# Query and key norms summed by column groups, with their scales folded into later factors

## The chip, the cores and the metric

The kernel runs on one core of one Trainium2 chip. The metric is the device time of one launch in microseconds (us), lower is better. The engines that the text names are TensorE (PE, its weight loads PEld), VectorE (DVE), ScalarE (ACT), GpSimd (POOL) and the queue that issues most transfers, SyncE (SP).

## The reference, cut to what matters

One inference step of a two-layer trunk over 512 prompt tokens and 8 sequences of 8 sample tokens, 576 tokens together, 1024 channels, in float32. Layer 0 mixes tokens by a gated delta rule with 8 heads of 128 channels, layer 1 by a diagonal state-space model; each is followed by a mixture of experts. The change lies in layer 0:

```python
qkv, conv_new = causal_short_conv(qkv, conv_buf, conv_w)      # four taps, then silu
q = l2norm(q.reshape(B, L, GDN_HEADS, GDN_DK)) * (GDN_DK ** -0.5)
k = l2norm(k.reshape(B, L, GDN_HEADS, GDN_DK))                # x * rsqrt(sum(x*x) + EPS)
beta = jax.nn.sigmoid(b_raw.astype(F32))
o, s_new = gated_delta_rule(q, k, v, g, beta, s0)
o = rmsnorm(o, o_norm) * jax.nn.silu(z.reshape(B, L, GDN_HEADS, GDN_DV).astype(F32))
```

In the delta rule each key appears as k times k beta, each value as v beta. A factor on one token's query scales that token's output, which the gated norm then divides by its own root mean square.

## The kernel before, in words

Tokens lie on the free axis: a block of 128 channels of q, k, v or z is 128 partitions by 576 columns. `PE` computes 32 such blocks `p0` to `p31` from the ring of weights (0 to 7 queries, 8 to 15 keys, 16 to 23 values, 24 to 31 z). Each engine has its own instruction stream, written out by hand, and runs it in order; semaphores are the only tie between them. The loop `for m in range(32)` stands in the streams of PE (L1333) and ACT (L1587), `for m in range(28)` in that of DVE (L1972), `for m in range(QKV)` in POOL's (L2459).

In turn m of this loop, for 2 <= m < 18:

- PE: projection `p{m}` (`project`, L834, 32 instructions), the norm sums `l{m-2}` of the head two blocks back (L1344: an all-ones matrix times the squares, so that every partition gets the sum of every column), the turn of an adaLN block (`adaln_turn`, L886), and the next adaLN block (`adaln`, L876, four column groups of 32 outputs).
- ACT: copies `p{m}` out of PSUM into `raw` (L1593), applies silu to block m-1 after its convolution (L1610), squares it (L1616), takes the square root of the sums `l{m-2}` (L1624), and copies the adaLN block (L1548). Each of silu and square root loads its function table.
- POOL: moves the few columns of history that the samples' convolution needs (L2466 to L2469).
- DVE: adds the adaLN bias (L1850), convolves block m from `raw` (prompt L1981 and L1983, samples L1985 and L1987), then takes the reciprocal of the root of head m-3 (L1995) and multiplies that head's 128 x 576 block by it (L1996).

The accumulators in PSUM are a ring of four buffers, `NACC = 4`, taken in PE's program order:

```python
def begin(name):
    n = state["n"]
    ...
    if n >= NACC:
        last = book["name", n - NACC]
        pe.wait_ge(reader(last), at("read:" + last))
```

So PE waits until the buffer's former content has been read. `reader` gives ACT for the stems listed in `READ_BY_SCALAR`, otherwise DVE. In the turns above four buffers are taken: `p`, `l`, `adaT`, `ada`. The adaLN blocks end with turn 19 (their last turn of an adaLN block is in turn 20).

In turn 19 PE also sums the log decays (`decay_totals`, L1317), which DVE reads in its turn 20. From turn 22 on the delta rule's tiles are prepared. Beta is used in `row_masks` (L1929), `CKBG` (L2015) and `value_rows` (L2086). After the delta rule, `osum` (L1365) sums the squares of the outputs by heads in rows, ACT takes the root (L1695), DVE the reciprocal (L2153), and PE spreads it over the channels again (`gains`, L1381).

Of the kernel before, what the change touches and what calls it, by code (L numbers as in the profile page):

```python
# [22 lines left out]
ALU = mybir.AluOpType  # L23
# [3 lines left out]
P = 128  # L27
# [6 lines left out]
H = 8  # L34
# [27 lines left out]
PI_LIM = 3.1415925  # L62
READ_BY_SCALAR = {"ssq", "ada", "l", "p", "X", "wT", "vn", "o", "sva", "oS", "osum", "u", "zt", "yg", "gg",
                  "tm", "baq", "rtq"}
# [75 lines left out]
def trunk(nc, d, o, book):  # L140
    units = ring_units()
    unit_no = {u: n for n, u in enumerate(units)}
    with ExitStack() as ctx:
# [3 lines left out]
        def sem(name):  # L147
            return ctx.enter_context(nc.semaphore(name))
# [87 lines left out]
        sq = [yflat[:, 1536 + T * i:1536 + T * (i + 1)] for i in range(2)]  # L236
        ln = [yflat[:, 2688 + T * i:2688 + T * (i + 1)] for i in range(2)]
        cs_in = extra[:, 0, 0:QKV * 24].rearrange("p (m b s) -> p m b s", b=NSEQ, s=3)
        cs_out = extra[:, 1, 0:QKV * 24].rearrange("p (m b s) -> p m b s", b=NSEQ, s=3)
        cp_out = extra[:, 1, 600:600 + QKV * 3].rearrange("p (m s) -> p m s", s=3)  # L240
        cw = extra[:, 1, 700:700 + QKV * CW].rearrange("p (m s) -> p m s", s=CW)
        BA, BB, BETA, GG, G1, G2, GCOL, GLAST, CKBG, CKDEC = range(10)

        s0v = [qkv[:, 8 * (h // 4):8 * (h // 4) + 8, P * (h % 4):P * (h % 4) + P] for h in range(H)]
# [118 lines left out]
        sample_input_ready = sem("sample_input_ready")  # L363
        l2_done = sem("l2_done")
        mod_ready = sem("mod_ready")
# [443 lines left out]
        def _(pe):  # L809
# [500 lines left out]
            def decay_totals():  # L1310

                pe.wait_ge(g_ready, at("gg"))
                ps = begin("G")
                for t, c0, n in tiles:
                    for b, mask in ((0, cst[0:n, tri(t), 0:n]),
                                    (1, ones[0:n, 0:n] if t < 4 else cst[0:n, ONES8, 0:n])):
                        mm = pe.matmul(ps[0:n, b, 8 * t:8 * t + 8], mask, gt[0:n, GG, t, :], start=True, stop=True,  # L1317
                                       skip_group_check=True)
                mm.then_inc(acc_full, 1)

# [12 lines left out]
            for m in range(32):  # L1333
                n = unit_no["w_in", 0, m // 2]
                w = weights(n).rearrange("p (m k c) -> p m k c", m=2, k=KD)
                project(f"p{m}", w[:, m % 2], hT)
                if m == 0:
                    narrow_turn("ba", ba_rows, 16)
                book["unit_read", n] = state["n"]
                if 2 <= m < 18:  # L1340
                    pe.wait_ge(l2_squares_ready, at(f"l2sq{m - 2}"))
                    ps = begin(f"l{m - 2}")
                    for b in range(2):
                        mm = pe.matmul(ps[:, b, 0:HT], ones[:, :], sq[m % 2][:, HT * b:HT * b + HT],  # L1344
                                       start=True, stop=True)
                    mm.then_inc(acc_full, 1)
                if 1 <= m <= N_LATE:
                    adaln_turn(*LATE[m - 1])
                if m < N_LATE:
                    adaln(*LATE[m])  # L1350
                if m == 19:
                    decay_totals()
                if m == 23:
                    pe.wait_ge(l2_done, at("l215"))
                if 23 <= m < 28:
                    products(m - 23)
                if 22 <= m < 27:
                    decay_sums(m - 22)
# [55 lines left out]
        def _(act):  # L1414
# [172 lines left out]
            for m in range(32):  # L1587
# [25 lines left out]
                if 1 <= m <= 16:  # L1613
# [4 lines left out]
                    act.wait_ge(l2_squares_ready, now(l2_squares_ready))  # L1618
                if 2 <= m < 18:
                    act.wait_ge(acc_full, filled(f"l{m - 2}"))  # L1620
                    if m >= 4:
                        act.wait_ge(l2_done, at(f"l2{m - 4}"))
                    is_q = m - 2 < 8
                    act.activation(halves(ln[m % 2]), tok(f"l{m - 2}"), ACT.Sqrt,  # L1624
                                         bias=small[:, 1:2] if is_q else small[:, 0:1],
                                         scale=float(P) if is_q else 1.0).then_inc(
                                             act_drained, up(act_drained, f"read:l{m - 2}"))
                    act.wait_ge(act_drained, now(act_drained))
# [40 lines left out]
            for t in range(4):  # L1669
# [10 lines left out]
                if t < 3:  # L1680
# [13 lines left out]
            act.wait_ge(acc_full, filled("osum"))  # L1694
            act.activation(rb[:, 0:HT // 2], buf("osum")[:, 0, 0:HT // 2], ACT.Sqrt, bias=small[:, 0:1],  # L1695
                           scale=1.0 / P).then_inc(act_drained, up(act_drained, "read:osum"))
            act.wait_ge(act_drained, now(act_drained))
# [76 lines left out]
        def _(dve):  # L1774
# [147 lines left out]
            for i in range(2):  # L1922
                step(dve.memset(raw[i][:, 0:3], 0.0))

            def row_masks(t):

                n = tiles[t][2]
                for k, mask, factor, label in ((AT, tri(t), GG, f"ru{t}"), (EX, IDENT, BETA, f"rub{t}")):
                    tt(um(k, t, n), bc(cst[0:n, mask, 0:n], 1, H), bc(gt[0:n, factor, t, :], 2, n), ALU.mult).then_inc(  # L1929
                        row_masks_ready, up(row_masks_ready, label))  # L1930
                    dve.wait_ge(row_masks_ready, now(row_masks_ready))

            def decay_diff(t):
# [38 lines left out]
            for m in range(28):  # L1972
# [20 lines left out]
                if 3 <= m < 19:  # L1993
                    dve.wait_ge(act_drained, at(f"read:l{m - 3}"))
                    step(dve.reciprocal(ln[(m - 3) % 2], ln[(m - 3) % 2]))  # L1995
                    tt(qkv[:, m - 3, :], qkv[:, m - 3, :], ln[(m - 3) % 2], ALU.mult).then_inc(  # L1996
                        l2_done, up(l2_done, f"l2{m - 3}"))
                    dve.wait_ge(l2_done, now(l2_done))
                if m == 20:
                    dve.wait_ge(acc_full, filled("G"))  # L2000
                    for b, dst in ((0, GCOL), (1, GLAST)):
                        step(dve.tensor_copy(gt[:, dst, 0:4, :],
                                             buf("G")[:, b, 0:32].rearrange("p (t h) -> p t h", t=4)))
                        ins = dve.tensor_copy(gt[0:TS, dst, 4, :], buf("G")[0:TS, b, 32:40])
                        if b:
                            ins.then_inc(dve_drained, up(dve_drained, "read:G"))
                            dve.wait_ge(dve_drained, now(dve_drained))
                        else:
                            step(ins)
                    tt(gt[:, G2], gt[:, GLAST], gt[:, GCOL], ALU.subtract).then_inc(  # L2010
                        log_decay_ready, up(log_decay_ready, "gcol"))
                    dve.wait_ge(log_decay_ready, now(log_decay_ready))
                if m == 21:
                    dve.wait_ge(decay_cols_ready, at("ecol"))
# [67 lines left out]
            def value_rows(t):  # L2082

                n = tiles[t][2]
                dve.wait_ge(acc_full, filled(f"vt{t}"))
                tt(ur(VB, t, n), flatbuf(f"vt{t}", H, P)[0:n], bc(gt[0:n, BETA, t, :], 2, P), ALU.mult).then_inc(  # L2086
                    dve_drained, up(dve_drained, f"read:vt{t}"))
# [53 lines left out]
            def sample_state(h):  # L2141
# [8 lines left out]
                dve.wait_ge(dve_drained, now(dve_drained))  # L2150

            dve.wait_ge(act_drained, at("read:osum"))
            dve.reciprocal(rb[:, 0:HT // 2], rb[:, 0:HT // 2]).then_inc(o_root_ready, 1)  # L2153
# [514 lines left out]
```

## Time and profile before

| | |
|---|---|
| time, median of 3 runs | 1490.29 us (1489.02 to 1490.43) |
| profiled execution | span of 1490.8 us, first to last instruction; no other time is recorded for it |
| PE busy | 1298.3 us, 87% |
| DVE busy | 639.8 us, 43% |
| ACT busy | 351.9 us, 24% |
| POOL busy | 145.7 us, 10% |
| HBM | 204 GB/s over the span |

Busy shares are means over stages that have different limits. The page also cuts the span into 40 slices of 37.3 us, with the busy share of each engine in tenths (9 is 90% or more) and the clock that was granted to TensorE in tenths of 2.4 GHz:

```profile
PE   5999999999998899549999669989999549999854
DVE  3668777586623435601111179874111601111107
ACT  3445454343111300401111062201001501111003
PEclk9899999999899899769999869969999869999986
DMA  8556656962122412569999462698312069999824
```

The loop described above begins in the second slice; turn 20 begins at 267.10 us, in the eighth. In the rows further down, a line of the time order gives start, duration, engine, line, operation, output <- inputs, partitions x columns and count, and in brackets the idle time of the engine before it and what ended that.

### The profile page before, as it was taken

To read this page: it belongs to the slowest core of one execution; us is meant where nothing else is said; L and a number is where in the kernel's file an instruction comes from. 1 tells how busy PE (TensorE), PEld (TensorE's weight loads), DVE (VectorE), ACT (ScalarE), POOL (GpSimd) and SP (SyncE) were. 2 spreads that over 40 slices of the span, in tenths; PEclk is the share of its full clock that TensorE was granted. 3 is DMA by queue.
4 is the path that set the end of the run, shared out by engine and by line. 5 is a ranking of instruction groups with operands and counts; after the bars stand their busy time and mean duration, and the time that the engine had idled before them with its cause. 6 is when DMAs were issued, how large, how long until landed. Compare 5 with 4: busy or idle time off the path is not lost. (4 is left out here: it accounts for less than half of the span.)

```text
span 1490.8 us, 22600 instructions
## 1 busy us (share of the span) xinstructions
PE 1298.3 (87%) x9262; PEld 1062.0 (71%) x9262; DVE 639.8 (43%) x1120; ACT 351.9 (24%) x451; POOL 145.7 (10%) x268
## 2 busy tenths in 40 slices
PE   5999999999998899549999669989999549999854
PEld 4787787777788777348887557887777348887734
DVE  3668777586623435601111179874111601111107
ACT  3445454343111300401111062201001501111003
POOL 0111121210000000083000110100000020000011
PEclk9899999999899899769999869969999869999986
DMA  8556656962122412569999462698312069999824
GB/s 343 222 217 275 245 205 257 367 251 59 44 45 73 156 29 65 197 231 392 359 354 357 159 254 59 118 191 242 113 57 75 12 229 341 353 360 351 301 91 149
DMA packets 113491, 305.50 MB, mean 205 GB/s; under 512 B 40512, under 2 KB 66880, under 8 KB 89600
## 3 DMA queue, kind: packets, MB, share of 16 engines
q1 hardware_dynamic: 107728, 282.31, 53.6%
q0 software_dynamic: 5680, 22.02, 4.2%
q8 instruction: 60, 0.98, 0.3%
q14 instruction: 23, 0.19, 0.0%
HBM read 241.07 MB, written 63.23 MB: 204 GB/s over the span
## 5 line engine op out<-in xcount | busy, mean ns | idle before, releaser
L834 PE MATMUL acc<-hT,ring 128*128 128x288 f32 x1280 | 322.0, 412 | 7.7 <-DVE hT L1802 7.7
L834 PEld LDWEIGHTS acc<-hT,ring 128*128 128x128 f32 x1280 | 243.6, 192 | 80.1 <-issue 15.2
L1139 PEld LDWEIGHTS acc<-zT,ring 128*128 128x128 f32 x2176 | 253.1, 195 | 20.3 <-issue 14.3
L1139 PE MATMUL acc<-zT,ring 128*128 128x128 f32 x2176 | 254.0, 279 | 4.6 <-ACT zT L1478 2.3
L1147 PE MATMUL acc<-ring,zT 128*128 128x512 f32 x272 | 124.9, 602 | 8.6 <-DVE zT L2250 2.9
L2250 DVE TENSOR_TENSOR zT<-zT,acc 128x256 f32<-128x256 f32 x32 | 13.5, 421 | 249.6 <-ACT zT L1483 249.6
L1147 PEld LDWEIGHTS acc<-ring,zT 128*128 128x128 f32 x272 | 48.9, 190 | 64.3 <-issue 62.1
L834 PE MATMUL acc<-yT,ring 128*128 128x288 f32 x384 | 93.3, 406 | 0.0
L2255 DVE COPY yT<-acc 128x1024 f32<-128x1024 f32 x32 | 39.2, 1225 | 124.8 <-PE acc L1147 124.8
L834 PEld LDWEIGHTS acc<-yT,ring 128*128 128x128 f32 x384 | 73.1, 190 | 20.0
L1483 ACT ACTIVATE zT<-acc 128x256 f32<-128x256 f32 x32 | 12.3, 384 | 316.4 <-PE acc L1139 316.4
L1130 PE MATMUL acc<-cst,yT 128*128 128x128 f32 x272 | 37.6, 284 | 52.4 <-DMA yT<-xs 52.4
L1130 PEld LDWEIGHTS acc<-cst,yT 128*128 128x128 f32 x272 | 32.5, 147 | 53.9 <-issue 50.5
L1395 PE MATMUL acc<-yT,ring 128*128 128x288 f32 x256 | 65.0, 417 | 0.3 <-issue 0.3
L1995 DVE RECIPROCAL yT<-yT 128x576 f32<-128x576 f32 x16 | 60.0, 3753 | 0.6
L1395 PEld LDWEIGHTS acc<-yT,ring 128*128 128x128 f32 x256 | 49.6, 195 | 14.6 <-issue 0.6
L1983 DVE SCALAR_TENSOR_TENSOR big<-yT,extra,big 128x512 f32<-128x512 f32 x72 | 54.1, 752 | 2.6
L2505 POOL DMA_INDIRECT xs<-big,row_of x20 | 19.1, 954 | 359.5 <-DVE row_of L2228 354.0
L2429 DVE TENSOR_TENSOR hT<-acc,extra 128x576 f32<-128x576 f32 x8 | 6.1, 758 | 110.9 <-ACT extra L1763 110.9
L876 PE MATMUL acc<-ring,zT 128*32 128x128 f32 x1536 | 49.4, 282 | 3.3 <-DMA ring<-in_w_mod_mix 3.3
L1203 PE MATMUL acc<-cst,big 128*128 128x128 f32 (+1 forms) x80 | 15.6, 362 | 37.5 <-DVE big L2287 37.5
L876 PEld LDWEIGHTS acc<-ring,zT 128*32 128x32 f32 x1536 | 41.7, 113 | 7.5 <-DMA ring<-in_w_mod_mix 3.3
(408 smaller groups left out, 1651.9 us busy)
## 6 DMA issues: line engine op xcount, KB each, us to landing
ring<-in_w SPq DMA_DIRECT2D x102, 1024.0 KB, 8.0
ring<-in_w_mod_mix SPq DMA_DIRECT2D x24, 1024.0 KB, 10.5
ring<-in_w_mod_ffn SPq DMA_DIRECT2D x24, 1024.0 KB, 8.7
yT<-xs SPq DMA_DIRECT2D x34, 512.0 KB, 8.4
ring<-in_w_in SPq DMA_DIRECT2D x16, 1024.0 KB, 12.5
ys<-yT SPq DMA_DIRECT2D x32, 512.0 KB, 8.0
xs<-S SPq DMA_DIRECT2D x3, 4096.0 KB, 34.3
ring<-in_glu SPq DMA_DIRECT2D x8, 1024.0 KB, 8.1
```

The costliest lines, as they stand in the source:

```text
L834: mm = pe.matmul(ps[:, b, 0:HT], w[:, k, :], rhs[:, k, HT * b:HT * b + HT], start=(k == 0), stop=(k == KD - 1))
L876: mm = pe.matmul(ps[B * g:B * g + B, 0, 0:P], c32[:, 4 * kh + k, :], w[:, k, P * g:P * g + P], start=(kh == 0 and k == 0), stop=(kh == 1 a ...
L1130: mm = pe.transpose(xt[:, k, :], x[:, P * k:P * (k + 1)], cst[:, IDENT, :])
L1139: mm = pe.matmul(acc[:, H_ACC, x, P * f:P * (f + 1)], wv[:, f, k, :], xt[:, k, :], start=(k == 0), stop=(k == KD - 1), skip_group_check=True)
L1147: mm = pe.matmul(y[:, b, :], hd[:, P * f:P * (f + 1)], w2[:, D * f + 512 * b:D * f + 512 * (b + 1)], start=(f == 0), stop=(f == 1))
L1203: mm = pe.transpose(out[:, k, :], otok[t % 2][0:n, P * k:P * (k + 1)], cst[0:n, IDENT, 0:n])
L1395: mm = pe.matmul(ps[:, b, 0:HT], w[:, m % 2, k, :], yT[:, k, HT * b:HT * b + HT], start=(k == 0), stop=(k == KD - 1))
L1983: step(stt(dst, raw[m % 2][:, j:j + SEQ], cw[:, m, j:j + 1], dst, ALU.mult, ALU.add))
L1995: step(dve.reciprocal(ln[(m - 3) % 2], ln[(m - 3) % 2]))
L2250: tt(hid[j], s1[j], acc[:, H_ACC, 1, 0:2 * P], ALU.mult).then_inc(hid_ready, 1)
L2255: dve.tensor_copy(yc[j], acc[:, Y_ACC + j].rearrange("p b c -> p (b c)")).then_inc(yc_ready, 1)
L2505: pool.indirect_dma_start(xs[:, :], bass.IndirectOffsetOnAxis(ap=row_of[0:n, k, t:t + 1], axis=0), htok[t][0:n, :], None).then_inc(scatter ...
```

## The change

The norm sums (`head_sums`) no longer go to all partitions. The columns of a head are cut into four groups, and each group's sums go to 32 partitions of its own: 4 x 144 columns for a query head; for a key head 4 x 128 prompt columns and, in the second bank, the 64 sample columns. DVE adds them to `q_sums` or `k_sums` with a mask that has a one in the row of that head (`head_sums_add`), so that all heads share one tile of rows. This takes the place of ACT's square root, and of DVE's reciprocal and multiplication, in the turn. The accumulators `l` are read by DVE, and `"l"` leaves `READ_BY_SCALAR`.

The query's scale is not applied to q. `q_sums` times `EPS * P` plus a constant is added to the mean squares of the output ahead of the gated norm's root, by an operation of DVE between `osum` and ACT's square root. For the keys, ACT takes one square root of all sums in turn 19, DVE one reciprocal, PE brings it from rows to tokens with two small matmuls at the end of `decay_totals`, which moves to turn 20, and DVE multiplies beta by it twice (`key_norm_factors`): once for the values, twice for the keys.

```diff
--- before.py
+++ after.py
@@ -60,7 +60,7 @@
 TWO_PI_LO = 0.0019353071795864769
 BIG = 1e30
 PI_LIM = 3.1415925
-READ_BY_SCALAR = {"ssq", "ada", "l", "p", "X", "wT", "vn", "o", "sva", "oS", "osum", "u", "zt", "yg", "gg",
+READ_BY_SCALAR = {"ssq", "ada", "p", "X", "wT", "vn", "o", "sva", "oS", "osum", "u", "zt", "yg", "gg",
                   "tm", "baq", "rtq"}
 
 
@@ -234,12 +234,15 @@
         raw = [yflat[:, 640 * i:640 * i + T + 3] for i in range(2)]
         sraw = [yflat[:, 1280 + 88 * i:1280 + 88 * (i + 1)].rearrange("p (b s) -> p b s", s=11) for i in range(2)]
         sq = [yflat[:, 1536 + T * i:1536 + T * (i + 1)] for i in range(2)]
-        ln = [yflat[:, 2688 + T * i:2688 + T * (i + 1)] for i in range(2)]
+
+        q_sums = sb("q_sums", [P, HT // 2])
+        k_sums, k_root = (yflat[:, 2688 + 192 * i:2688 + 192 * (i + 1)] for i in range(2))
...
         BA, BB, BETA, GG, G1, G2, GCOL, GLAST, CKBG, CKDEC = range(10)
+        BETA_V = BB
 
...
@@ -1316,6 +1319,22 @@
                                     (1, ones[0:n, 0:n] if t < 4 else cst[0:n, ONES8, 0:n])):
                         mm = pe.matmul(ps[0:n, b, 8 * t:8 * t + 8], mask, gt[0:n, GG, t, :], start=True, stop=True,
                                        skip_group_check=True)
+                pe.wait_ge(k_norms_ready, 1)
+                for rows, c0, w in ((P, 0, B), (TS, B, H)):
+                    mm = pe.matmul(ps[0:rows, 0, 64 + c0:64 + c0 + w], k_root[:, 4 * c0:4 * c0 + rows],
+                                   cst[:, SEL, 0:w], start=True, stop=True, skip_group_check=True)
+                mm.then_inc(acc_full, 1)
+
+            def head_sums(j):
+
+                pe.wait_ge(l2_squares_ready, at(f"l2sq{j}"))
+                ps, src = begin(f"l{j}"), sq[j % 2]
+                w = HT // 2 if j < H else P
+                for g in range(4):
+                    mm = pe.matmul(ps[B * g:B * g + B, 0, 0:w], ones[:, 0:B], src[:, w * g:w * g + w],
+                                   start=True, stop=True, skip_group_check=True)
+                if j >= H:
+                    mm = pe.matmul(ps[0:B, 1, 0:TS], ones[:, 0:B], src[:, SEQ:T], start=True, stop=True)
                 mm.then_inc(acc_full, 1)
 
...
@@ -1338,20 +1357,15 @@
                     narrow_turn("ba", ba_rows, 16)
                 book["unit_read", n] = state["n"]
                 if 2 <= m < 18:
-                    pe.wait_ge(l2_squares_ready, at(f"l2sq{m - 2}"))
-                    ps = begin(f"l{m - 2}")
-                    for b in range(2):
-                        mm = pe.matmul(ps[:, b, 0:HT], ones[:, :], sq[m % 2][:, HT * b:HT * b + HT],
-                                       start=True, stop=True)
-                    mm.then_inc(acc_full, 1)
+                    head_sums(m - 2)
                 if 1 <= m <= N_LATE:
                     adaln_turn(*LATE[m - 1])
                 if m < N_LATE:
                     adaln(*LATE[m])
-                if m == 19:
+                if m == 20:
                     decay_totals()
                 if m == 23:
-                    pe.wait_ge(l2_done, at("l215"))
+                    pe.wait_ge(qkv_silu_done, at("act15"))
                 if 23 <= m < 28:
                     products(m - 23)
                 if 22 <= m < 27:
@@ -1616,15 +1630,10 @@
                     act.activation(sq[(m - 1) % 2], qkv[:, m - 1, :], ACT.Square).then_inc(
                         l2_squares_ready, up(l2_squares_ready, f"l2sq{m - 1}"))
                     act.wait_ge(l2_squares_ready, now(l2_squares_ready))
-                if 2 <= m < 18:
-                    act.wait_ge(acc_full, filled(f"l{m - 2}"))
-                    if m >= 4:
-                        act.wait_ge(l2_done, at(f"l2{m - 4}"))
-                    is_q = m - 2 < 8
-                    act.activation(halves(ln[m % 2]), tok(f"l{m - 2}"), ACT.Sqrt,
-                                         bias=small[:, 1:2] if is_q else small[:, 0:1],
-                                         scale=float(P) if is_q else 1.0).then_inc(
-                                             act_drained, up(act_drained, f"read:l{m - 2}"))
+                if m == 19:
+                    act.wait_ge(dve_drained, at("ksum"))
+                    act.activation(k_root, k_sums, ACT.Sqrt, bias=small[:, 0:1]).then_inc(
+                        act_drained, up(act_drained, "k_root"))
                     act.wait_ge(act_drained, now(act_drained))
                 if m < N_LATE:
                     modulation(*LATE[m])
@@ -1692,8 +1701,9 @@
             act.wait_ge(o_squares_ready, now(o_squares_ready))
             load_table(ACT.Sqrt)
             act.wait_ge(acc_full, filled("osum"))
-            act.activation(rb[:, 0:HT // 2], buf("osum")[:, 0, 0:HT // 2], ACT.Sqrt, bias=small[:, 0:1],
-                           scale=1.0 / P).then_inc(act_drained, up(act_drained, "read:osum"))
+            act.wait_ge(dve_drained, at("o_sums"))
+            act.activation(rb[:, 0:HT // 2], rb[:, 0:HT // 2], ACT.Sqrt).then_inc(
+                act_drained, up(act_drained, "read:osum"))
             act.wait_ge(act_drained, now(act_drained))
             norm(1, 1)
 
@@ -1921,6 +1931,8 @@
             dve.wait_ge(prompt_input_ready, at(f"h0_{KD - 1}"))
             for i in range(2):
                 step(dve.memset(raw[i][:, 0:3], 0.0))
+            start(dve.memset(q_sums[:, :], 0.0))
+            step(dve.memset(k_sums, 0.0))
 
             def row_masks(t):
 
@@ -1929,6 +1941,35 @@
                     tt(um(k, t, n), bc(cst[0:n, mask, 0:n], 1, H), bc(gt[0:n, factor, t, :], 2, n), ALU.mult).then_inc(
                         row_masks_ready, up(row_masks_ready, label))
                     dve.wait_ge(row_masks_ready, now(row_masks_ready))
+
+            def head_sums_add(j):
+
+                dve.wait_ge(acc_full, filled(f"l{j}"))
+                row, ps = cst[:, MISC, 72 + j:73 + j], buf(f"l{j}")
+                if j < H:
+                    stt(q_sums[:, :], ps[:, 0, 0:HT // 2], row, q_sums[:, :], ALU.mult, ALU.add).then_inc(
+                        dve_drained, up(dve_drained, f"read:l{j}"))
+                    dve.wait_ge(dve_drained, now(dve_drained))
+                    if j == H - 1:
+                        step(ts(q_sums[:, :], q_sums[:, :], EPS * P, EPS * EPS * P, ALU.mult, ALU.add))
+                    return
+                step(stt(k_sums[:, 0:P], ps[:, 0, 0:P], row, k_sums[:, 0:P], ALU.mult, ALU.add))
+                stt(k_sums[0:B, P:P + TS], ps[0:B, 1, 0:TS], row[0:B], k_sums[0:B, P:P + TS], ALU.mult, ALU.add).then_inc(
+                    dve_drained, up(dve_drained, f"read:l{j}", "ksum"))
+                dve.wait_ge(dve_drained, now(dve_drained))
+
+            def key_norm_factors():
+
+                r = buf("G")[:, 0, 64:104].rearrange("p (t h) -> p t h", h=H)
+                for f, g in ((BETA, BETA_V), (BETA_V, BETA)):
+                    start(tt(gt[:, g, 0:4], gt[:, f, 0:4], r[:, 0:4], ALU.mult))
+                    ins = tt(gt[0:TS, g, 4], gt[0:TS, f, 4], r[0:TS, 4], ALU.mult)
+                    if g == BETA:
+                        ins.then_inc(dve_drained, up(dve_drained, "read:G"))
+                    else:
+                        start(ins)
+                    dve.wait_ge(dve_order, now(dve_order))
+                dve.wait_ge(dve_drained, now(dve_drained))
 
             def decay_diff(t):
 
@@ -1991,25 +2032,22 @@
                             ins.then_inc(conv_done, up(conv_done, f"conv{m}"))
                             dve.wait_ge(conv_done, now(conv_done))
                 if 3 <= m < 19:
-                    dve.wait_ge(act_drained, at(f"read:l{m - 3}"))
-                    step(dve.reciprocal(ln[(m - 3) % 2], ln[(m - 3) % 2]))
-                    tt(qkv[:, m - 3, :], qkv[:, m - 3, :], ln[(m - 3) % 2], ALU.mult).then_inc(
-                        l2_done, up(l2_done, f"l2{m - 3}"))
-                    dve.wait_ge(l2_done, now(l2_done))
+                    head_sums_add(m - 3)
+                if m == 19:
+                    dve.wait_ge(act_drained, at("k_root"))
+                    dve.reciprocal(k_root, k_root).then_inc(k_norms_ready, 1)
+                    dve.wait_ge(k_norms_ready, 1)
                 if m == 20:
                     dve.wait_ge(acc_full, filled("G"))
                     for b, dst in ((0, GCOL), (1, GLAST)):
                         step(dve.tensor_copy(gt[:, dst, 0:4, :],
                                              buf("G")[:, b, 0:32].rearrange("p (t h) -> p t h", t=4)))
-                        ins = dve.tensor_copy(gt[0:TS, dst, 4, :], buf("G")[0:TS, b, 32:40])
-                        if b:
-                            ins.then_inc(dve_drained, up(dve_drained, "read:G"))
-                            dve.wait_ge(dve_drained, now(dve_drained))
-                        else:
-                            step(ins)
+                        step(dve.tensor_copy(gt[0:TS, dst, 4, :], buf("G")[0:TS, b, 32:40]))
                     tt(gt[:, G2], gt[:, GLAST], gt[:, GCOL], ALU.subtract).then_inc(
                         log_decay_ready, up(log_decay_ready, "gcol"))
                     dve.wait_ge(log_decay_ready, now(log_decay_ready))
+                if m == 20:
+                    key_norm_factors()
                 if m == 21:
                     dve.wait_ge(decay_cols_ready, at("ecol"))
                     step(stt(gt[:, CKBG], gt[:, G1], -1.0, gt[:, BETA], ALU.mult, ALU.mult))
@@ -2083,7 +2121,7 @@
 
                 n = tiles[t][2]
                 dve.wait_ge(acc_full, filled(f"vt{t}"))
-                tt(ur(VB, t, n), flatbuf(f"vt{t}", H, P)[0:n], bc(gt[0:n, BETA, t, :], 2, P), ALU.mult).then_inc(
+                tt(ur(VB, t, n), flatbuf(f"vt{t}", H, P)[0:n], bc(gt[0:n, BETA_V, t, :], 2, P), ALU.mult).then_inc(
                     dve_drained, up(dve_drained, f"read:vt{t}"))
                 dve.wait_ge(dve_drained, now(dve_drained))
 
@@ -2149,6 +2187,9 @@
                     dve_drained, up(dve_drained, f"snew{h}", *[f"read:suS{h - j}" for j in range(2) if h % 2]))
                 dve.wait_ge(dve_drained, now(dve_drained))
 
+            dve.wait_ge(acc_full, filled("osum"))
+            stt(rb[:, 0:HT // 2], buf("osum")[:, 0, 0:HT // 2], 1.0 / P, q_sums[:, :], ALU.mult, ALU.add).then_inc(
+                dve_drained, up(dve_drained, "o_sums"))
             dve.wait_ge(act_drained, at("read:osum"))
             dve.reciprocal(rb[:, 0:HT // 2], rb[:, 0:HT // 2]).then_inc(o_root_ready, 1)
             dve.wait_ge(o_root_ready, 1)
```

## Rows read from the trace of the kernel before

**Rows 1.** Windows: busy us (and instructions) per engine, clock, DMA share, GB/s.
```profile
core 0: us, PE busy (x) PEld busy (x) DVE busy (x) ACT busy (x) POOL busy (x), PEclk, DMA share, GB/s
80.00:264.00 184.00, 184.00 (x1697) 147.36 (x1699) 140.00 (x188) 88.06 (x112) 31.87 (x66) 1.00 0.57 231
```

**Rows 2.** Order of time, one turn of the loop, all engines.
```profile
109.21 1.13 PE L1344 MATMUL acc<-yT,ones 128*128 128x288 f32 x4
...
109.46 0.65 ACT L1593 ACTIVATE yT<-acc 128x576 f32<-128x576 f32 x1 [5.31 <-PE acc L834]
...
110.18 0.38 PE L886 MATMUL acc<-cst,rb 128*128 128x128 f32 x2
110.21 0.50 DVE L1981 TENSOR_SCALAR big<-yT,extra 128x512 f32<-128x512 f32 x1 [2.10 <-ACT yT L1593]
...
110.49 1.95 PE L876 MATMUL acc<-ring,zT 128*32 128x128 f32 x64
...
110.75 2.33 DVE L1983 SCALAR_TENSOR_TENSOR big<-yT,extra,big 128x512 f32<-128x512 f32 x3
...
112.38 8.03 PE L834 MATMUL acc<-hT,ring 128*128 128x288 f32 x32
...
113.40 0.93 DVE L1987 SCALAR_TENSOR_TENSOR big<-yT,extra,big 128x64 f32<-128x64 f32 x3
...
114.36 3.75 DVE L1995 RECIPROCAL yT<-yT 128x576 f32<-128x576 f32 x1
...
120.24 1.14 PE L1344 MATMUL acc<-yT,ones 128*128 128x288 f32 x4
```

**Rows 3.** Lines by form, 72 to 262 us: count, busy us, mean ns, idle before.
```profile
L1995 DVE RECIPROCAL yT<-yT 128x576 f32<-128x576 f32 x16 | 60.0, 3753 | 0.6
L1983 DVE SCALAR_TENSOR_TENSOR big<-yT,extra,big 128x512 f32<-128x512 f32 x51 | 38.4, 752 | 1.8
L876 PE MATMUL acc<-ring,zT 128*32 128x128 f32 x1088 | 33.2, 274 | 0.0
L876 PEld LDWEIGHTS acc<-ring,zT 128*32 128x32 f32 x1088 | 28.7, 110 | 2.0
...
L1987 DVE SCALAR_TENSOR_TENSOR big<-yT,extra,big 128x64 f32<-128x64 f32 x51 | 14.5, 285 | 1.8
```

**Rows 4.** Windows of 2 us around a gap in PE's work in the delta rule.
```profile
430.00:432.00 2.00, 0.10 (x1) 0.13 (x1) 1.76 (x2) 0.00 (x0) 0.14 (x1) 0.92 0.60 123
432.00:434.00 2.00, 2.00 (x10) 2.00 (x11) 0.00 (x0) 0.00 (x0) 0.00 (x0) 0.50 0.03 8
434.00:436.00 2.00, 2.00 (x15) 2.00 (x15) 0.00 (x0) 0.46 (x1) 0.00 (x0) 0.73 0.00 0
```

**Rows 5.** Order of time, PE, behind that gap.
```profile
431.90 3.55 PE L865 MATMUL acc<-ring 128*128 128x128 f32 x16 [2.68 <-DVE ring L2049]
```

**Rows 6.** Windows of 2 us around the gap ahead of the first routing.
```profile
604.00:606.00 2.00, 0.00 (x0) 0.00 (x0) 1.96 (x2) 0.00 (x0) 0.00 (x0) 0.94 1.01 422
...
612.00:614.00 2.00, 2.00 (x17) 1.34 (x13) 1.33 (x4) 1.74 (x3) 0.00 (x0) 0.85 1.02 430
```

**Rows 7.** Order of time, PE, behind that gap.
```profile
608.15 6.86 PE L1093 MATMUL acc<-hT,wr 128*32 128x288 f32 x32 [7.57 <-DVE hT L1802]
```

**Rows 8.** Order of time, PE, the projection behind the decay totals.
```profile
267.10 9.72 PE L834 MATMUL acc<-hT,ring 128*128 128x288 f32 x32
```

**Rows 9.** Windows of 1 us, from within that projection.
```profile
268.00:269.00 1.00, 1.00 (x4) 0.71 (x3) 0.04 (x1) 0.00 (x0) 0.00 (x0) 0.50 1.00 410
```

**Rows 10.** Order of time, all engines, at the gated norm's root.
```profile
511.57 4.07 PE L1365 MATMUL acc<-yT,cst 128*32 128x144 f32 x64 [1.41 <-ACT yT L1690]
...
515.77 0.38 ACT L1695 ACTIVATE rb<-acc,small 128x144 f32<-128x144 f32 x1 [2.73 <-PE acc L1365]
516.28 1.05 DVE L2153 RECIPROCAL rb<-rb 128x144 f32<-128x144 f32 x1 [4.69 <-ACT rb L1695]
```

More of the change, by code:

```diff
@@ L363, in trunk @@
         sample_input_ready = sem("sample_input_ready")
-        l2_done = sem("l2_done")
+        k_norms_ready = sem("k_norms_ready")
         mod_ready = sem("mod_ready")
```

## The prediction, made before the changed kernel ran

> **What bounds the kernel now.** I read the forty slices first, then a window over the stretch that the edits touch, then one turn of its loop in order of time, and then looked elsewhere for what the clock does after an idle TensorE. The slices put the edited loop (projection blocks 0 to 19) in slices 3 to 7, with PE at 9. The window says more: in 184 us PE is busy for 184.00 us at a granted clock of 1.00, while DVE works 140.00 us and ACT about half of the time [rows 1]. So TensorE sets the pace here, and what leaves DVE or ACT is worth nothing by itself: the reciprocal of 3753 ns per head and the square-root activation with its table load run beside PE. One turn takes 120.24 - 109.21 = 11.03 us from one head's norm sums to the next [rows 2], and in that order on PE: the sums of head m-2 (0.97 us until the next operation starts), the turn of an adaLN block, the adaLN block (1.95 us), and the projection of block m+1 (8.03 us).
>
> The number that decides stands beside it. ACT copies a projection as soon as PE has ended it (109.46, 0.65 us), DVE's convolution starts at 110.21 and its last tap ends at 113.40 + 0.93 = 114.33; only then does DVE go on in its program, at 114.36, with the part of the turn that the change replaces [rows 2].
>
> **The wait that the change adds.** PE fills a ring of four accumulator buffers in program order, and a turn of this loop fills exactly four: projection, norm sums, adaLN turn, adaLN. So the sums of head j+1 go into the buffer of head j. Before, ACT read that buffer in its square root, a turn ahead of PE's need. In the changed kernel DVE reads it, and DVE's read of head m-3 stands behind the convolution of block m in the same turn. That convolution needs block m, which PE has only just finished when it arrives at the sums of head m-2. PE therefore stands through ACT's copy, the whole convolution and the add, each turn. Queued behind it on PE are the adaLN turn, the adaLN block and the next projection; nothing else is there to do, and ACT and DVE wait for that projection in turn.
>
> The size, query heads: the add starts where the reciprocal started, 114.36. Its length is taken between two rows of the same operation, 512 columns at 752 ns and 64 at 285 ns, 1.04 ns a column, so 0.37 us for 144 [rows 3]. DVE followed ACT by 0.10 us at 110.11 to 110.21 [rows 2]; I take the same for DVE to PE, an estimate. PE goes on at 114.36 + 0.37 + 0.10 = 114.83 in place of 109.21: 5.62 us. Key heads have two adds, of 128 and of 64 columns, 0.35 + 0.03 + 0.29, so PE goes on at 115.13: 5.92 us. The release of each of the 16 heads is waited for once: heads 0 to 14 by the next head's sums, head 15 by the adaLN turn of turn 18, which falls on its buffer. That is 8 x 5.62 + 8 x 5.92 = 92.3 us.
>
> **What PE saves.** The sums took 0.97 us a head. Four column groups of 32 outputs take their place: 8 instructions of 144 columns for a query head. The nearest row is the adaLN block, 128*32 with 128 columns, 1088 instructions in 33.2 us of busy time, 30.5 ns each [rows 3], so 8 x 30.5 x 144/128 = 0.27 us; for a key head 8 x 30.5 ns and two more for 64 columns, about 0.30 us. Saved: 8 x 0.70 + 8 x 0.67 = 11.0 us. That is all the gain there is, and here it is only a deduction.
> What the Trainium skill says against this term: "TensorE: Matmul & The Clock Gate", Part 3 (the mechanism), has a weight load overlap a running matmul only when the row group differs, and these four groups share all rows. By that, 8 loads of 110 ns in series would be 0.88 us a head, the saving 0.1, and the time some 10 us longer. The trace does not bear it out: for the adaLN block 1088 loads of 110 ns fit into 28.7 us [rows 3].
>
> **What the idle does to the clock.** A stall of nearly 6 us a turn is new in a stretch that had none, and elsewhere in this trace the granted clock falls to half after such gaps. After 2.68 us without work for PE it read 0.92, 0.50 and 0.73 in three rows of 2 us, about 3.4 us at 1.2 GHz, nearly all of it under the matmuls that follow: 1.6 to 1.7 us lost [rows 4, 5]. After 7.57 us it was low from the row that reads 0.94 to the one that reads 0.85, with three rows of 0.50 between: 6.8 us, some 2.4 of them still idle, so 2.2 us lost [rows 6, 7]. A projection that ran into such a stretch without any gap took 9.72 us where others take 8.03, 1.69 us more, with the clock at 0.50 meanwhile [rows 2, 8, 9]. Bounds for one stall: nothing, if the clock holds, and 10.3 us, if it stays at half through all of a turn's PE work (11.03 less the 0.7 saved). I take 1.7 us, the row with the same instructions, between what the shorter and the longer gap cost: 16 x 1.7 = 27 us.
>
> **The rest.** Gone are 16 reciprocals, 16 multiplications and 16 square roots with two table loads each; all lay beside a full PE, so this is 0. It leaves DVE idle until the next copy, and it cannot shorten the stall, as the stall starts at the end of PE's own projection. The key norms' root, its reciprocal (a third of 3753 ns for 192 columns, 1.25 us) and four small products for beta (about 0.2 us each) come in turns 19 and 20 on ACT and DVE, while PE does a projection of 8 us; their cover is that projection, and uncovered they would cost 1.25 + 0.8 = 2 us once. The decay totals move from behind block 19 to behind block 20 with their 2.2 us: the same work, the half-clock projection that follows moves along. No DMA is added or moved; weight loads wait for PE as before, and have more time. Two memsets before the first convolution lie where DVE waits for the first projection. At the gated norm's root an add of 144 columns is put ahead of ACT's square root, in a chain where PE has nothing to do from the last sum until the gains: osum, square root, reciprocal [rows 10]. That costs 0.37 + 0.10 = 0.5 us.
>
> **The sum.** 92.3 - 11.0 + 27 + 0.5 = 108.8 us. The span of the profiled execution is 1490.8 us, 0.5 above the median of the runs shown, so 1599.6 against the span, and some 1599 to 1600 for a median. I say 1600.
>
> **Rivals.**
> A. Faster: the release comes in time, and PE, which bounds the loop, gets shorter sums. Then the time is 1490.8 - 11.0 + 0.5 = 1480.3. For it: PE is the bound, and DVE is freed of 4.5 us a turn. Against it: freed time lies behind the convolution, not ahead of it. It decides at one point: whether the add of head m-3 has ended when PE ends block m. By the rows it can't start before 5.15 us later.
> B. The stall is there, the clock holds at 2.4 GHz: 1490.8 + 81.8 = 1572.6. For it: the stall comes once in a turn that is otherwise dense work, which neither of the two gaps was. Against it: half-speed followed the shorter gap of the two, and this one is twice as long [rows 4, 5].
> C. The clock never recovers within a turn: 10.3 us more for each, 165 us, 1737. Against it: after either gap it came back within some 4.5 us of work. A middle form, two stretches in place of one (3.4 us a turn), gives 1627 and counts as the upper part of my own case.
> D. The loads of the column groups run one after the other: 16 x 0.6 = 10 us more, 1609.
>
> **How the numbers follow.** My case has 0.72, B 0.15, C 0.05, D 0.04, A 0.04. My case alone spans 1585 to 1630, by 0.7 to 3.4 us of clock loss a stall and 0.3 us either way in the length of a stall. The range of 1568 to 1632 takes in B and D and leaves out A, C and the ends of my own. What a measurement can tell from no change is about 0.2%, 3 us. Faster has 0.04 (A); the same 0.01, since only a stall cut to about 0.7 us would give it; slower 0.95.
>
> **What would show it.** In the changed profile, the norm sums on PE should sit idle for 5.5 to 6 us before each of 15 heads, put down to DVE's add (or to what DVE does just before it), and once more before an adaLN turn. A turn should take 17 to 18 us in place of 11.03, key heads 0.3 us more than query heads, PE in this stretch should be busy six or seven tenths at a clock under 1.00, and projections should take 8.03 us plus what the clock takes. The sums should take 0.3 us. DVE's convolution should follow ACT's copy as before. Everything behind turn 20 should have its old length, but for half a microsecond at the gated norm. A PE without gaps in this loop would prove me wrong at the root; gaps with projections of 8.03 us would prove the clock term wrong alone.

## The result, and the profile after

The changed kernel takes 1615.39 us, the median of 4 runs (1608.57 to 1618.17), against 1490.36 us before (4 runs, 1489.02 to 1492.04): a ratio of 1.0842, 95% interval 1.0815 to 1.0869. The forecast was 1600, with a range of 1568 to 1632. The profiled execution has a span of 1616.5 us, 125.7 above the 1490.8 of before.

The page of the changed kernel, its slices of 40.4 us each. PE was at 9 throughout the loop before; now slices 3 to 9 read 6 and 7, DVE 2 and 3, and the clock 8:

```profile
PE   5976677778999988983899984998999839999864
...
DVE  3622322224867144354011116986411240111106
...
PEclk8988888889999897996899996996899968999986
```

The busy shares of DVE and ACT fell as the edits promised, and the time rose. The window over the stalled turns says it in one row (columns as in [rows 1]): in 278 us PE works 192.41, at a mean clock of 0.83. Before, it read 184.00 of 184.00 at 1.00 [rows 1].

```profile
92.00:370.00 278.00, 192.41 (x1606) 146.79 (x1606) 70.12 (x165) 33.03 (x58) 29.64 (x60) 0.83 0.38 147
```

One turn in order of time, the answer to [rows 2]. The line numbers are those of the changed kernel: L1607 is ACT's copy of a projection, L2022 to L2028 the convolution, L1950 the new add, L1334 the sums in column groups, L889 the turn of the adaLN block, L879 the adaLN block, L837 the projection.

```profile
133.69 8.57 PE L837 MATMUL acc<-hT,ring 128*128 128x288 f32 x32
...
142.35 0.65 ACT L1607 ACTIVATE yT<-acc 128x576 f32<-128x576 f32 x1 [8.20 <-PE acc L837]
...
143.11 0.50 DVE L2022 TENSOR_SCALAR big<-yT,extra 128x512 f32<-128x512 f32 x1 [12.62 <-ACT yT L1607]
...
143.64 2.33 DVE L2024 SCALAR_TENSOR_TENSOR big<-yT,extra,big 128x512 f32<-128x512 f32 x3
...
...
146.29 0.93 DVE L2028 SCALAR_TENSOR_TENSOR big<-yT,extra,big 128x64 f32<-128x64 f32 x3
147.25 0.37 DVE L1950 SCALAR_TENSOR_TENSOR q_sums<-acc,cst,q_sums 128x144 f32<-128x144 f32 x1
...
147.77 0.71 PE L1334 MATMUL acc<-yT,ones 128*32 128x144 f32 x8 [5.50 <-DVE q_sums L1950]
...
148.41 0.80 PE L889 MATMUL acc<-cst,rb 128*128 128x128 f32 x2
...
149.13 3.28 PE L879 MATMUL acc<-ring,zT 128*32 128x128 f32 x64
```

Read it from the end of the projection: copy, convolution, add, and only then PE's next operation, which sat idle for 5.50 us. The operations right behind the wait are long: 0.80 us for the turn of the adaLN block where [rows 2] have 0.38, 3.28 for the adaLN block where they have 1.95. The idle is the same for every head of a kind, by the source view of the sums (microseconds and times, by what ended it):

```profile
  DVE q_sums L1950: 44.0, 8
  DVE yT L1957: 40.5, 7
```

8 x 5.50 and 7 x 5.79 us, and a sixteenth wait of 5.79 before the adaLN turn of turn 18:

```profile
370.04 0.77 PE L889 MATMUL acc<-cst,rb 128*128 128x128 f32 x2 [5.79 <-DVE yT L1957]
```

The whole stretch runs from the first sums to projection 19. Its ends, and in between one turn whose projection ran at full clock, in order of time on PE:

```profile
76.56 0.45 PE L1334 MATMUL acc<-yT,ones 128*32 128x144 f32 x8
...
97.53 8.03 PE L837 MATMUL acc<-hT,ring 128*128 128x288 f32 x32
111.06 0.71 PE L1334 MATMUL acc<-yT,ones 128*32 128x144 f32 x8 [5.50 <-DVE q_sums L1950]
...
374.07 8.03 PE L837 MATMUL acc<-hT,ring 128*128 128x288 f32 x32
```

It takes 297.51 us where it took 178.72 (76.11 to 254.83 in the kernel before), so 118.8 of the 125.7 us lie here. A turn takes 18.4 us on average (92.78 to 350.75, 14 turns), where 17 to 18 were forecast.

The clock around that last stall, in rows of 2 us (columns as in [rows 1]; the clock is the third number from the right). It is at half before the stall is over and stays there under the adaLN operations:

```profile
366.00:368.00 2.00, 0.00 (x0) 0.00 (x0) 1.89 (x4) 0.00 (x0) 1.20 (x2) 0.73 0.00 0
368.00:370.00 2.00, 0.00 (x0) 0.00 (x0) 1.71 (x6) 0.00 (x0) 0.00 (x0) 0.50 0.00 0
370.00:372.00 2.00, 1.96 (x26) 1.69 (x30) 0.63 (x3) 0.00 (x0) 0.00 (x0) 0.50 0.00 0
372.00:374.00 2.00, 2.00 (x48) 1.73 (x36) 0.00 (x0) 0.00 (x0) 0.00 (x0) 0.56 0.00 0
```

At the gated norm's root the chain grew as the edit says, the answer to [rows 10]. From the first sum to the reciprocal it takes 5.02 us where it took 4.71:

```profile
630.67 4.07 PE L1379 MATMUL acc<-yT,cst 128*32 128x144 f32 x64 [1.41 <-ACT yT L1699]
...
634.91 0.31 DVE L2191 SCALAR_TENSOR_TENSOR rb<-acc,q_sums 128x144 f32<-128x144 f32 x1 [4.23 <-PE acc L1379]
635.34 0.32 ACT L1705 ACTIVATE rb<-rb 128x144 f32<-128x144 f32 x1 [3.20 <-DVE rb L2191]
635.69 1.05 DVE L2194 RECIPROCAL rb<-rb 128x144 f32<-128x144 f32 x1 [0.47 <-ACT rb L1705]
```

### The profile page after: what moved, and what is told of

It is laid out like the page before. It is cut to its first block and busy times, and to the rows that moved or that the text cites. A ratio compares the mean times of both kernels' runs of the same rounds, so it can differ in the third digit from the quotient of the medians.

```text
span 1616.5 us, 22710 instructions
## 1 busy us (share of the span) xinstructions
PE 1330.6 (82%) x9346; PEld 1080.2 (67%) x9346; DVE 578.4 (36%) x1121; ACT 301.8 (19%) x406; POOL 142.2 (9%) x268
## 5 line engine op out<-in xcount | busy, mean ns | idle before, releaser
L837 PE MATMUL acc<-hT,ring 128*128 128x288 f32 x1280 | 322.4, 412 | 7.7 <-DVE hT L1812 7.7
L837 PEld LDWEIGHTS acc<-hT,ring 128*128 128x128 f32 x1280 | 243.7, 192 | 81.6 <-issue 16.5
L837 PE MATMUL acc<-yT,ring 128*128 128x288 f32 x384 | 93.3, 406 | 0.0
L2022 DVE TENSOR_SCALAR big<-yT,extra 128x512 f32<-128x512 f32 x24 | 11.9, 497 | 209.4 <-ACT yT L1607 209.3
L837 PEld LDWEIGHTS acc<-yT,ring 128*128 128x128 f32 x384 | 73.0, 190 | 20.2
L1334 PE MATMUL acc<-yT,ones 128*32 128x144 f32 (+1 forms) x128 | 10.7, 421 | 84.6 <-DVE q_sums L1950 44.0
L879 PE MATMUL acc<-ring,zT 128*32 128x128 f32 x1536 | 71.2, 361 | 2.9 <-DMA ring<-in_w_mod_mix 2.9
L879 PEld LDWEIGHTS acc<-ring,zT 128*32 128x32 f32 x1536 | 59.4, 149 | 11.9 <-issue 5.4
L1334 PEld LDWEIGHTS acc<-yT,ones 128*32 128x32 f32 x128 | 3.6, 138 | 91.3 <-issue 91.3
```

What stands on the lines that cost most here:

```text
L837: mm = pe.matmul(ps[:, b, 0:HT], w[:, k, :], rhs[:, k, HT * b:HT * b + HT], start=(k == 0), stop=(k == KD - 1))
L879: mm = pe.matmul(ps[B * g:B * g + B, 0, 0:P], c32[:, 4 * kh + k, :], w[:, k, P * g:P * g + P], start=(kh == 0 and k == 0), stop=(kh == 1 a ...
L1334: mm = pe.matmul(ps[B * g:B * g + B, 0, 0:w], ones[:, 0:B], src[:, w * g:w * g + w], start=True, stop=True, skip_group_check=True)
```

## The experiments

Two theories stood against each other. Theory 1: PE waits for DVE's read, which stands behind the convolution, and the idle costs clock on top. Theory 2: the small matmuls in column groups are the trouble, wherever they are read.

### The add ahead of the convolution

```diff
                 if 2 <= m < N_LATE + 2:
                     modulation(*LATE[m - 2])
+                if 3 <= m < 19:
+                    head_sums_add(m - 3)
                 if m < QKV:
...
-                if 3 <= m < 19:
-                    head_sums_add(m - 3)
```

> The changed kernel with one block moved: DVE adds a head's sums ahead of the convolution of its turn, not behind it. Theory 1 (the wait of PE for DVE's read, and the clock that it costs, make the loss): the read is over before PE has ended the projection, so no idle stands before the sums, the clock of the loop reads 1.00, a turn takes 11.03 - 0.6 = 10.4 us, and the time is 1490.4 - 9.4 + 0.5 = 1481 (1478 to 1484). Theory 2 (the sums in column groups are what hurts: small matmuls that run slowly or pull the clock down, wherever DVE reads them): the sums are the same, so the time stays above 1520.

Measured: 1486.67 us, the median of 12 runs (1479.14 to 1490.42), against 1490.04 for the kernel before (17 runs, 1486.79 to 1495.08): ratio 0.9972, interval 0.9955 to 0.999. The whole loss is gone with an order of two lines. The sums, their matmuls and the add are those of the changed kernel, so theory 2 falls. PE has no wait left, and the clock of the stretch is 1.00 (order of time on PE, one turn, then a window):

```profile
120.08 8.03 PE L837 MATMUL acc<-hT,ring 128*128 128x288 f32 x32
128.04 0.45 PE L1334 MATMUL acc<-yT,ones 128*32 128x144 f32 x8
128.42 0.49 PE L889 MATMUL acc<-cst,rb 128*128 128x128 f32 x2
128.84 1.95 PE L879 MATMUL acc<-ring,zT 128*32 128x128 f32 x64
130.72 8.03 PE L837 MATMUL acc<-hT,ring 128*128 128x288 f32 x32
138.68 0.45 PE L1334 MATMUL acc<-yT,ones 128*32 128x144 f32 x8
```

```profile
76.00:260.00 184.00, 184.00 (x1871) 142.88 (x1860) 81.39 (x190) 40.03 (x70) 35.38 (x71) 1.00 0.60 242
```

The size was missed: 1478 to 1484 was expected. The sums do take 0.38 us where [rows 2] have 0.97, but a turn is 138.68 - 128.04 = 10.64 us and not 10.44. From a projection to the sums it is 7.96 us where it was 7.86, and the turn of the adaLN block takes 0.42 where it took 0.31. From the first sums to projection 19 it is 172.90 us (74.83 to 247.73) where it was 178.72, so the loop gives 5.8 us, and not 9.4. With the other terms of the expectation that makes 1485.

### The stall filled with matmuls that nobody reads

Thirteen matmuls of 224 columns go to a bank of the adaLN turn's accumulator that holds nothing, ahead of each of the 16 waits. They are no part of the result.

```diff
+            def keep_busy(block):
+
+                for i in range(13):
+                    pe.matmul(buf("adaT%d_%d" % block)[:, 1, 0:224], ones[:, :], hT[:, i % 8, 0:224], start=True,
+                              stop=True, skip_group_check=True)
...
                 pe.wait_ge(l2_squares_ready, at(f"l2sq{j}"))
+                if j:
+                    keep_busy(LATE[j])
                 ps, src = begin(f"l{j}"), sq[j % 2]
...
+                if m == 18:
+                    keep_busy(LATE[16])
```

> The changed kernel with 13 matmuls of 128 x 224 ahead of each waiting operation, into a bank that nothing reads: about 5.1 of the 5.5 to 5.8 us of each stall are filled, the wait itself stays. Theory 1 in two terms: 16 stalls stay (93 us from start to start), the clock term of some 35 us goes, so 1615 - 35 = 1580 (1570 to 1585), with a clock of 1.00 in the loop and turns of about 16.1 us. If the part beyond the stalls is not the clock's but belongs to the small operations themselves, the time stays at 1610 or above.

Measured: 1574.3 us, the median of 4 runs (1570.3 to 1578.71), ratio 1.0547, interval 1.0521 to 1.0572. PE starts the sums as late as in the changed kernel, and yet 41 us of the 125 are gone. Its order of time on PE (L1331 are the filling matmuls, L1342 the sums):

```profile
128.25 8.03 PE L837 MATMUL acc<-hT,ring 128*128 128x288 f32 x32
136.11 5.08 PE L1331 MATMUL acc<-hT,ones 128*128 128x224 f32 x26
141.69 0.45 PE L1342 MATMUL acc<-yT,ones 128*32 128x144 f32 x8 [0.50 <-DVE q_sums L1960]
142.07 0.49 PE L889 MATMUL acc<-cst,rb 128*128 128x128 f32 x2
142.49 1.96 PE L879 MATMUL acc<-ring,zT 128*32 128x128 f32 x64
144.38 8.03 PE L837 MATMUL acc<-hT,ring 128*128 128x288 f32 x32
```

A turn is 16.13 us, with every operation at its short length, and the clock of the stretch is 1.00 (columns as in [rows 1]):

```profile
76.00:300.00 224.00, 216.15 (x1845) 180.73 (x1844) 63.96 (x149) 32.70 (x57) 27.68 (x56) 1.00 0.45 175
```

So the long operations behind the stalls of the changed kernel are the clock's doing, and the clock's doing comes from the idle. This splits the loss in two: 84 us (1574.3 - 1490.0) are the waits less the shorter sums, and the clock's part lies in the remaining 41. In the loop it is 34 us: from the first sums to projection 19 the filled kernel takes 263.18 us (77.20 to 340.38), and the changed one 34.3 more. The clock itself agrees: in the changed kernel's loop, windows of half a microsecond give 16 stretches at 1.2 GHz, 13 of 6.8 us and 3 of 3.4 us, 99 us together, 27 of them idle; half of the other 72 us is 36. The filled kernel's loop has none. The other 7 of the 41 us, between medians, are not of the loop; 5 of them are the state-space layer's in these two executions, by the account at the end.

### Shorter stalls

The add behind the four prompt taps, ahead of the samples' part (`head_sums_add(m - 3)` moved to the line ahead of DVE's wait for the history):

> The changed kernel with DVE's add between the convolution's prompt taps and its sample part: the stall is shorter by the sample part, 1.22 us, so about 4.3 us (query heads) and 4.6 us (key heads). Theory 1: 16 x 1.22 = 19.5 us less if the clock's cost per stall stays at 2.2 us, so 1596; up to 12 us less again if that cost falls to 1.4 us, 1584. Theory 2: no change from 1615.

Measured: 1587.98 us, the median of 5 runs (1585.25 to 1595.41), ratio 1.064, interval 1.0616 to 1.0665. The add behind the first tap:

> The changed kernel with DVE's add behind the first of the four prompt taps: the stall is about 2.0 us (query heads) and 2.3 us (key heads). Theory 1 without a fall of the clock after so short a gap: 1481 + 16 x 2.15 = 1515. Theory 1 with a fall as after the gap of 2.68 us in the kernel before, 1.7 us each: 1542. Theory 2: no change from 1615.

Measured: 1535.44 us, the median of 4 runs (1532.97 to 1539.97), ratio 1.03, interval 1.0273 to 1.0327. Both times lie where theory 1 puts them; the second lies between its two cases. The waits before the sums of the first query heads in the one and in the other (order of time, PE):

```profile
142.09 0.71 PE L1334 MATMUL acc<-yT,ones 128*32 128x144 f32 x8 [4.25 <-DVE q_sums L1950]
```

```profile
129.62 0.45 PE L1334 MATMUL acc<-yT,ones 128*32 128x144 f32 x8 [1.89 <-DVE q_sums L1950]
...
130.42 3.42 PE L879 MATMUL acc<-ring,zT 128*32 128x128 f32 x64
...
158.05 0.45 PE L1334 MATMUL acc<-yT,ones 128*32 128x144 f32 x8 [1.89 <-DVE q_sums L1950]
...
158.85 1.95 PE L879 MATMUL acc<-ring,zT 128*32 128x128 f32 x64
```

With a stall of 1.89 us the adaLN block behind it ran at half clock in one turn (3.42 us) and at full clock in another (1.95). By windows of half a microsecond, 10 of the 16 stalls were followed by a low stretch of 3.4 us, 17 us of time together. Six of the key heads' waits, 2.18 us each, are put down to ACT's square by the profile; that square is of a later head than the sums wait for, and it ends within 0.15 us of the add, so the add remains the cause.

### The kernel before, with a late release

```diff
             stem = name[:min(name.find(c) for c in name if c.isdigit())] if any(c.isdigit() for c in name) else name
+            if stem == "l":
+                return l2_done
...
-                                             act_drained, up(act_drained, f"read:l{m - 2}"))
+                                             act_drained, up(act_drained, f"lroot{m - 2}"))
...
-                        l2_done, up(l2_done, f"l2{m - 3}"))
+                        l2_done, up(l2_done, f"l2{m - 3}", f"read:l{m - 3}"))
```

DVE's own wait is renamed with ACT's label. Nothing of the change is in this kernel.

> The kernel before, with one thing changed: the accumulator of the norm sums counts as read when DVE has multiplied the head by its reciprocal, and not when ACT has taken the root. The sums are the old ones, in full width; nothing is added. Theory 1 (the release that stands behind a convolution on DVE is the loss): PE stands from its projection's end to the end of the multiplication, 118.91 + 0.1 - 109.21 = 9.8 us a turn by the rows of the kernel before, 16 times, 157 us, and some 2 us of clock each, 35 us: 1490 + 192 = 1682 (1660 to 1705). Theory 2 (the column groups or the small operations make the loss): 1490.

Measured: 1696.87 us (2 runs, 1692.69 and 1701.04) against 1487.11 for the kernel before: ratio 1.1396, interval 1.1332 to 1.1459. A kernel with the old sums in full width, the old square roots and the old reciprocals loses 210 us by the place of one release alone. Its order of time, PE (L1346 are the sums, L1998 DVE's multiplication):

```profile
144.21 2.26 PE L1346 MATMUL acc<-yT,ones 128*128 128x288 f32 x4 [9.68 <-DVE big L1998]
```

### The two operations in column groups side by side

In the kernel with the early add, PE's `head_sums(m - 2)` is moved behind `adaln_turn`, and so next to `adaln`, whose matmuls are in column groups too.

> The kernel with DVE's add ahead of the convolution, and on PE the norm sums behind the turn of the adaLN block in place of ahead of it, so that both operations in column groups stand side by side. In the run with the early add a turn took 10.64 us where the saving at the sums alone (0.97 to 0.38 us) would give 10.44: 0.1 us went at the change into column groups (7.96 in place of 7.86 us from a projection to the sums) and 0.1 us at the change out of them (0.42 in place of 0.31 us for the turn of the adaLN block). Theory 1 (these two changes are the price): both go, since the adaLN block pays one of them anyway, a turn is 10.4 to 10.5 us and the time 2 to 4 us under that run's 1486.7, so 1483 to 1485. Theory 2 (the 0.2 us belong to the sums wherever they stand): 1486.7.

Measured: 1483.86 us, the median of 12 runs (1477.59 to 1487.27), against 1487.11 for the kernel before (17 runs): ratio 0.9969, interval 0.9947 to 0.9991. Its order of time, PE:

```profile
107.96 0.45 PE L1334 MATMUL acc<-yT,ones 128*32 128x144 f32 x8
108.23 1.93 PE L879 MATMUL acc<-ring,zT 128*32 128x128 f32 x64
110.09 8.03 PE L837 MATMUL acc<-hT,ring 128*128 128x288 f32 x32
117.95 0.39 PE L889 MATMUL acc<-cst,rb 128*128 128x128 f32 x2
118.27 0.45 PE L1334 MATMUL acc<-yT,ones 128*32 128x144 f32 x8
```

A turn is 118.27 - 107.96 = 10.31 us where the early add alone had 10.64: the sums now take 0.27 us, the projection 7.86 and the adaLN turn 0.32 again. In the rows theory 1 is right, and by more than it said. In the total it can't be told: against the kernel before the two ratios are 0.9969 and 0.9972, with overlapping intervals. Both lie 0.3% under the kernel before, with intervals that end just below 1, and with that far under the changed one.

## Why the prediction was right

**The wait: right in its place and in its size.** Forecast were 5.62 and 5.92 us from start to start, 92.3 in all. From the start of a projection at full clock to the sums it is now 13.53 us (97.53 to 111.06) where it was 7.86, so 5.67; for key heads 5.96; 8 x 5.67 + 8 x 5.96 = 93.0. The add took 0.37 us as forecast, and DVE's convolution its old 4.1. The number of waits, 15 heads and one adaLN turn, was right as well. The early add and the late release show the cause from both sides: without the new operations a late release makes the wait appear, and with them an early read makes it go.

**What PE saves: the step that was mis-sized.** The forecast took 0.97 to 0.27 us a head, 11.0 us. The rate was right: beside the adaLN block the sums do take 0.27. Standing alone, as in the changed kernel's program, they take 0.38 in the early-add kernel, and the operations ahead and behind are 0.10 and 0.11 us longer. What was left out is this change between full-width and column-group matmuls, 0.3 us a head. From the first sums to projection 19 the early-add kernel gains 5.8 us. Rival D, weight loads one after the other at 110 ns, is out: 8 loads and 8 matmuls end within 0.38 us. The Trainium skill's sentence on weight loads and row groups ("TensorE: Matmul & The Clock Gate", Part 3, the mechanism) differs from this, and the measurement decides.

**The clock: the right mechanism, too small.** Forecast were 1.7 us a stall, 27 in all; the loop shows 34, 2.1 a stall (36 by the half-microsecond windows). What failed is the choice of the row: the projection of [rows 8] lost 1.69 us in one stretch at half clock, but after a stall of 5.5 us it was two stretches' length, 6.8 us, in 13 of 16 cases, as after the longer gap of [rows 6]. That gap's 2.2 us was the nearer row, with a stall that lies between 2.68 and 7.57 us. The forecast's own middle form, two stretches in place of one, is what came; it cost less than the 3.4 us put on it because 27 us of the low time were idle. Rival B, no clock loss, is out; so is C, since each turn's projection ended at full clock.

**The rest.** The chain at the gated norm's root grew by 0.31 us; 0.5 was forecast. The key's root, its reciprocal and the products for beta stayed beside PE's projections, as forecast. The two small matmuls had no price in the forecast; they are PE's own work and took 0.55 us once (394.32 to 394.87). The half-clock projection behind the decay totals was to move along with them; in the changed kernel it is not there, as the two projections behind them take 15.79 us together, where one took 9.72 [rows 8]. In the kernels with the filled stalls and with the add behind the taps it is back (a low stretch of 3.4 us at 361.6 and at 372.0); why was not tested. The terms as measured are 93.0 - 7.1 + 34 + 0.3 = 120 us, where 7.1 is 16 times the shorter sums (0.59 and 0.52) less 0.11 for the adaLN turn. The stretch of the loop itself grew by 118.8. The profiled execution is longer by 125.7 us. Of what this leaves, 6.3 us lie behind the gated norm's reciprocal (980.8 us to the end of the span, where it was 974.5), and 5 of these in the state-space layer: its increments ran for 54.8 us from first to last where they ran for 49.9 before. The same stretch took 49.4, 49.8, 60.2 and 50.6 us in the first four experiments and 55.6 and 49.3 in the last two, which change nothing there. That this is chance is likely and was not tested.

**Rival A was one move away.** The forecast of 1480.3 for a release in time was met to within 7 us by the kernel whose add stands ahead of the convolution (1486.67), and most of the difference is the mis-sized saving.

## What to carry to other kernels

When the reader of a buffer in a ring moves to another engine, look up where the read stands in that engine's program, and what the work ahead of it waits for: here it waited for the very operation that PE had just ended, one turn before the buffer came round again. Freed busy time on DVE and ACT (61 and 50 us by the pages) was worth nothing beside a full PE, and an early read was worth 129 us. In this loop, which TensorE bounds, an idle gap of 4 to 6 us a turn cost its length and about 2 us more for the clock, and gaps of 2 us still cost about 1 us more. Other loops were not measured.

## What the runs showed of the hardware

The clock's cost for a stall that returns every turn, from windows of half a microsecond, as half of the low time that was not idle, a stall each: 0 for 0.5 to 0.9 us of idle (the filled stalls), 1.1 us for 1.9 to 2.2 us (10 of 16 stalls were followed by a low stretch), 2.0 us for 4.25 to 4.5, 2.3 us for 5.5 to 5.8, and 3.1 us for 9.7 (the late release). Over these five points it rises steeply up to some 4 us of idle, and slowly behind that.

The sums in column groups of 32 outputs between full-width operations cost 0.3 us a turn more than beside the adaLN block, which is in column groups too (a turn of 10.64 us against 10.31): 0.10 in the projection ahead (7.96 against 7.86), 0.11 in the sums (0.38 against 0.27) and 0.10 in the adaLN turn (0.42 against 0.32).
